# The last pass of the final norm, on ScalarE and GpSimd for four of nine tiles

### Which function is being tuned?

```python
y = y + combine[:, e:e + 1] * (a @ w_e_down[e])        # two experts a row
x = layer_norm(DEEPNORM_ALPHA * x + gate * ffn, ln_ffn_g[l], ln_ffn_b[l])

def layer_norm(x, g, b):
    return (layer_norm_plain(x) * g + b)               # (x - mu) * rsqrt(var + 1e-5)
```

### What does the change do?

For tiles 3, 4, 5 and 6 VectorE leaves out the pass of line 2184. ScalarE multiplies the tile in place by 1/std, after its square of two tiles later, and GpSimd then adds the shift row in place, after its 1/std of two tiles later. Two semaphores are new, and SyncE's store of these tiles waits for GpSimd's.

```diff
--- before.py
+++ after.py
@@ -366,6 +366,7 @@
             ("fin_variance", "fin_first", "fin_rstd", "fin_gained", "fin_ready")]
         s_csq = sem("fin_squares")
         s_cacc, s_yo = sem("fin_sum"), sem("y_out")
+        s_csc, s_cyp = sem("fin_scaled_by_act"), sem("fin_ready_by_pool")
         s_dg, s_gated = sem("weights_on_diagonals"), sem("fin_gated")
         s_go = sem("queue_order")
         s_fill = sem("unused_rows_cleared")
@@ -377,6 +378,7 @@
         pieces = ((0, 4, 3), (4, 8, 11), (8, 9, 16))
         act_parts = ((0, 1, 6), (1, 2, 7), (2, 4, 0))
         N_ACT = len(act_parts)
+        POOL_LAST = (3, 4, 5, 6)
 
         def width(s):
             _, i, tl, _, _ = groups[s]
@@ -860,7 +862,10 @@
 
             for t in range(TILES):
                 r = rows_of(t)
-                sp.wait_ge(s_cy, t + 1)
+                if t in POOL_LAST:
+                    sp.wait_ge(s_cyp, POOL_LAST.index(t) + 1)
+                else:
+                    sp.wait_ge(s_cy, t + 1 - sum(u < t for u in POOL_LAST))
                 dst = y_prompt[0, t * P:t * P + r, :] if t < LAST else y_sample[0]
                 sp.dma_start(dst, ya[t][0:r]).then_inc(s_yo, 16)
 
@@ -1684,6 +1689,10 @@
                     act.wait_ge(s_cve, v + 1)
                     A(yc[v][0:r], ya[v][0:r], ACT.Square, bias=fin_nm[0:r, v:v + 1],
                       accum_out=fin_sq[0:r, v:v + 1]).then_inc(s_csq, 1)
+                u = v - 2
+                if u in POOL_LAST:
+                    act.wait_ge(s_cg, u + 1)
+                    A(ya[u], ya[u], ACT.Copy, scale=ln_rstd[:, u:u + 1]).then_inc(s_csc, 1)
 
 
         @block.vector
@@ -2181,7 +2190,8 @@
                     dve.wait_ge(s_cnm, v + 1)
                     x = ya[v][0:r]
                     done(STT(x, x, fin_nm[0:r, v:v + 1], rows8[0:r, 2], ALU.add, ALU.mult), s_cg, v + 1)
-                    STT(x, x, ln_rstd[0:r, v:v + 1], rows8[0:r, 3], ALU.mult, ALU.add).then_inc(s_cy, 1)
+                    if v not in POOL_LAST:
+                        STT(x, x, ln_rstd[0:r, v:v + 1], rows8[0:r, 3], ALU.mult, ALU.add).then_inc(s_cy, 1)
 
 
         @block.gpsimd
@@ -2318,6 +2328,10 @@
                     pool.wait_ge(s_csq, v + 1)
                     step(G.tensor_scalar(fin_sq[0:r, c], fin_sq[0:r, c], 1.0 / D, EPS, ALU.mult, ALU.add))
                     G.tensor_tensor(ln_rstd[0:r, c], fin_sq[0:r, c], mhalf[0:r, 0:1], ALU.pow).then_inc(s_cnm, 1)
+                    u = v - 2
+                    if u in POOL_LAST:
+                        pool.wait_ge(s_csc, POOL_LAST.index(u) + 1)
+                        G.tensor_tensor(ya[u], ya[u], rows8[:, 3], ALU.add).then_inc(s_cyp, 1)
 
 
 def launch_shapes():
```

### Where does the old version spend its time?

One profiled execution on the slowest core, in us unless ns is written; L12 is line 12 of the kernel. 1 busy time (PEld: TensorE's weight loads), 2 busy tenths in 40 slices (PEclk: granted clock), 3 DMA queues, 4 the chain that ended last, 5 costly groups with the idle time before them and its releaser, 6 DMA issues.

```text
span 1338.9 us, 20793 instructions
## 1 busy us (share of the span) xinstructions
PE 1272.6 (95%) x7657; PEld 1003.9 (75%) x7658; DVE 747.7 (56%) x1032; ACT 552.8 (41%) x783; POOL 279.7 (21%) x431
## 2 busy tenths in 40 slices
PE   4999999999999999999999989999999999999994
PEld 2788887998788756666788868888888888888851
DVE  5745233324512066767778874449986332458648
ACT  0512023232213166556534254447875423357522
POOL 0144310002200066666322210000000000000053
PEclk9999999899999999999999999999999999999997
DMA  9954320102111271211433479669999251659764
GB/s 334 342 196 141 119 71 20 44 1 80 63 48 37 55 216 34 64 33 33 161 118 127 174 267 383 222 220 390 398 399 370 98 198 56 243 183 400 283 242 162
DMA packets 140523, 235.09 MB, mean 176 GB/s; under 512 B 58016, under 2 KB 60712, under 8 KB 140456
## 3 DMA queue, kind: packets, MB, share of 16 engines
q1 hardware_dynamic: 130088, 196.91, 41.4%
q0 software_dynamic: 6496, 23.60, 5.1%
q10 hardware_dynamic: 3872, 13.67, 2.5%
HBM read 198.47 MB, written 35.68 MB: 175 GB/s over the span
## 4 chain that ended last, share of the span: by engine, by line
PE 69%; DVE 5%; POOL 4%; issue 3%; ACT 1%; DMA 1%; POOLq 0%; ACTq 0%; DVEq 0%
PE psum L878 63%; POOL arena L2245 3%; PE psum L1107 2%; PE psum L1316 2%; PE psum L1322 1%; DVE arena L2184 1%; DVE arena L2183 1%; DVE arena L2176 1%; PE psum L1210 1%; DVE arena L2175 1%; PE psum L992 0%; DMA arena<-expert_rows,smalls 0%; PE psum L1004 0%; PE psum L1115 0%; POOL arena L2239 0%
## 5 line engine op out<-in xcount | busy, mean ns | idle before, releaser
L878 PE MATMUL psum<-arena 128*64 128x128 f32 (+10 forms) x1924 | 173.0, 323 | 22.1 <-DMA arena<-in_w_ada_mix 15.0
L878 PEld LDWEIGHTS psum<-arena 128*64 128x64 f32 (+5 forms) x1924 | 96.6, 134 | 95.8 <-issue 66.5
L878 PE MATMUL psum<-win_high,x_high 128*128 128x512 f32 x416 | 165.7, 399 | 1.1 <-DVE win_low L1842 1.1
L878 PE MATMUL psum<-high,h_high 128*128 128x512 f32 x416 | 161.9, 389 | 2.5 <-DVE h_low L2130 2.5
L878 PE MATMUL psum<-high,h_low 128*128 128x512 f32 x416 | 161.9, 389 | 0.0
L878 PE MATMUL psum<-win_low,x_high 128*128 128x512 f32 (+1 forms) x416 | 161.5, 391 | 0.0
L878 PE MATMUL psum<-win_high,x_low 128*128 128x512 f32 x384 | 149.8, 390 | 0.0
L2125 DVE TENSOR_TENSOR low_even<-raw_even,high 128x2048 fp32r<-128x2048 f32 x48 | 107.9, 2286 | 37.2 <-ACT high L1618 36.7
L2125 DVE TENSOR_TENSOR low_odd<-raw_odd,high 128x2048 fp32r<-128x2048 f32 x48 | 107.8, 2286 | 37.2 <-ACT high L1618 37.2
L1952 DVE TENSOR_TENSOR_SCAN arena<-arena,psum 128x512 f32<-128x512 f32 (+3 forms) x112 | 108.4, 1004 | 19.5 <-ACT arena L1562 19.4
L2245 POOL TENSOR_TENSOR arena<-arena 128x512 f32<-128x512 f32 (+4 forms) x116 | 97.0, 836 | 9.3
(11 more groups left out here) (286 smaller groups left out, 2280.2 us busy)
## 6 DMA issues: line engine op xcount, KB each, us to landing
raw_even<-in_w_e_gate SPq DMA_DIRECT2D x8, 2048.0 KB, 10.8
raw_even<-in_w_e_up SPq DMA_DIRECT2D x8, 2048.0 KB, 16.9
raw_even<-in_w_e_down SPq DMA_DIRECT2D x8, 2048.0 KB, 15.5
raw_odd<-in_w_e_gate SPq DMA_DIRECT2D x8, 2048.0 KB, 10.4
raw_odd<-in_w_e_up SPq DMA_DIRECT2D x8, 2048.0 KB, 16.7
raw_odd<-in_w_e_down SPq DMA_DIRECT2D x8, 2048.0 KB, 15.6
win<-in_w_in SPq DMA_DIRECT2D x7, 2048.0 KB, 8.6
expert_rows<-arena ACTq DMA_DIRECT2D x26, 512.0 KB, 6.3
```

The source lines that it names most:

```text
L878: pe_last[0] = nc.tensor.matmul(*x, **y)
```

### How fast was the old version?

| | us |
|---|---|
| median of 3 runs (1341.24 to 1345.72) | 1341.89 |
| the profiled execution | 1340.75 |
| its span | 1338.9 |
| busy in the span: TensorE matmul | 1272.6 |
| VectorE (DVE) | 747.7 |
| ScalarE (ACT) | 552.8 |
| GpSimd (POOL) | 279.7 |

### What did the forecast say?

VectorE's work per tile was taken to bound the kernel's end. Four shift passes saved 5.2 us, each addition cost VectorE 1.7 to 2.1 us, net 1.6 to 3.2 us lost: 1344.3 us, between 1338.8 and 1347.2.

### Did it help?

New time over old: 1.0042, so close to no change.

The kernel with the change takes 1346.25 us, the median of 20 runs (1343.73 to 1350.8), against 1340.94 us of 20 runs before (1337.22 to 1345.72): a ratio of 1.0042, with a 95% interval of 1.0033 to 1.0050. The change makes the kernel slower, by 4.4 to 6.7 us. The profiled execution took 1346.37 us, its span is 1344.5 us.

A forecast was written before the change was run, and what follows sets the result against it.

The forecast's parts named there:

- VectorE sets the end: In the last 41 us the chain of waits runs through VectorE almost without gap, so its work per tile sets the end.
- ScalarE's scaling is hidden, and the additions find little shelter: Final stage: ScalarE idles between its squares; its result arrives about when VectorE leaves its PSUM pass, the only long single-SBUF-input one.
- Each shift pass saves 1.30 us, 5.2 us in all: Four shift passes leave VectorE, 1.28 us each, about 1.30 with the step to the next instruction: 5.2 us on the chain.
- An addition of 1024 columns takes 2.1 to 2.6 us: Estimated length of each of GpSimd's four 128x1024 additions, both inputs in SBUF: 2.1 to 2.6 us.
- GpSimd and VectorE keep each other out: VectorE passes with two SBUF inputs and GpSimd's reads exclude each other; earlier, VectorE lost 1.9 us of GpSimd's 2.33.
- VectorE loses 0.8 of an addition: In the final stage VectorE loses a 0.8 share of each GpSimd addition, 1.7 to 2.1 us.
- Four equal additions: The four tiles' additions were priced alike: net 0.4 to 0.8 us lost per tile, 1.6 to 3.2 us over four.
- The sum: Final stage: 5.2 us saved, 1.7 to 2.1 us lost per addition, net 1.6 to 3.2 us lost; 1344.3 us.
- The class called likeliest: Whole kernel within 0.3% of the time before, chance 0.63; faster by over 0.3% had 0.11, slower 0.26.
- The way to slower that was named: Additions, made to wait as well, hold VectorE up 3.2 us each, four times 1.9 us net: 1349.5 us.

The follow-up runs named there:

- the second, 1.0023: The changed kernel, unedited, timed once more beside the kernel before: 1344.84 us against 1342.23 us, a ratio of 1.0023 (1.0011 to 1.0035).

### Why the prediction held its range, and where its sum was short

The main cause of the slowdown: while GpSimd adds the shift row to a tile, reading two tensors in SBUF for 2.34 us, VectorE's pass with two SBUF inputs that comes up stands still. Four additions hold VectorE up by 9.0 us, and the four passes that it no longer makes give back 4.8 us. With the additions alone taken out the final stage falls from 46.07 to 37.07 us and the kernel to 1337.2 us, under the 1342.2 us of the kernel before timed beside it.

- **VectorE sets the end: right.** The chain of waits runs through VectorE to its last pass, before and after, and with the additions gone the whole 4.8 us came off the stage.
- **ScalarE's scaling is hidden, and the additions find little shelter: right.** With ScalarE's scaling in place and the additions taken out VectorE lost nothing. Three of the four additions began 0.02 to 0.04 us ahead of VectorE's residual pass, which reads two tensors in SBUF, just as its gating pass, with one input from PSUM, was over.
- **Each shift pass saves 1.30 us, 5.2 us in all: a little too much.** A pass is recorded as 1.28 us, but the next instruction starts before its record ends: from the shift pass's start to the next pass's start are 1.20 us. The four saved 4.80 us, as the two traces and the kernel without the additions agree. The saving should have been read from the distance of starts, not from a duration with a gap added.
- **An addition of 1024 columns takes 2.1 to 2.6 us: right.** Each of the four took 2.33 or 2.34 us. The Trainium skill, page "GPSIMD Engine Reference", section "Performance versus the Vector engine", gives 4497 ns for an addition of 2048 float32 columns; half of that, an estimate, is 2.25 us, near the trace's 2.34.
- **GpSimd and VectorE keep each other out: right as a mechanism.** The same residual pass took 3.39 us beside the addition and 1.22 us without it. Beside 2.4 us of GpSimd clears, which read nothing, it also took 1.22 us, and so did the gating pass, which takes one input from PSUM, beside an addition. So GpSimd's being busy is not enough; the clears lack the reading, and the adding, which no run separates from it. The Trainium skill, page "SBUF — State Buffer", section "Who interferes with whom", states that a VectorE instruction with two SBUF inputs contends with a GpSimd instruction that reads SBUF, not with one that only writes it; these runs agree with both halves, 3.39 us beside the addition and 1.22 us beside the clears.
- **VectorE loses 0.8 of an addition: the step that failed.** The share came from a run of eight VectorE passes beside two GpSimd passes. Here VectorE lost nearly all that was left of the addition when its pass came up: 2.17 us of 2.31 us, and, where the addition had begun in the gating pass, 1.42 of 1.55 us. What it kept was about 0.14 us at either length, so a share was the wrong form. That a fixed amount was read as a share may be the reason for the 0.8, but this was not tried by itself. Three additions cost 2.17 us each, against 1.7 to 2.1 forecast.
- **Four equal additions: not quite.** The last one meets no gating pass before it. VectorE's shift pass had started 0.34 us ahead of it, took 3.76 us in place of 1.28 us all the same, and set the next pass back by 2.48 us, more than the addition's own 2.33 us.
- **The sum.** Forecast: four times 0.4 to 0.8 us lost, 1.6 to 3.2 us, 1344.3 us and most likely within 0.3%. Measured in the stage: three times 2.17 and one 2.48 us lost, 4.80 us saved, 4.2 us slower, and 4.4 to 6.7 us by the first timing of the whole. The loss in the stage is outside the forecast of 1.6 to 3.2 us: the saving was 8% too large (5.2 for 4.8 us) and the cost, 6.8 to 8.4 us for 9.0 us, 7 to 24% too small, and the result is the small difference of the two. The time, 1346.25 us, lies in the range of 1338.8 to 1347.2 us, in part by luck: the forecast counted from 1341.89 us, the 20 runs of the kernel before gave 1340.94 us, and the same ratio of 1.0042 on 1341.89 us would have been 1347.5 us. The class called likeliest, within 0.3%, was the wrong one by this timing; the second, 1.0023, lies within it.
- **The way to slower that was named, additions stretched to hold VectorE for 3.2 us each, did not come.** The addition took 2.34 us beside VectorE's waiting pass, as it did where its first 0.79 us lay beside the gating pass, and cost 2.17 to 2.48 us.

### What carries over to other kernels?

Moving a pass from VectorE to GpSimd pays only if GpSimd's reading falls beside VectorE passes that do not read two SBUF tensors: price it as GpSimd's whole duration, less what lies beside a pass with an input from PSUM, and compare that with the distance of starts that VectorE saves. Here an addition of 2.34 us cost VectorE 2.17 to 2.48 us, and 1.42 us where 0.79 us of it lay beside a gating pass, against 1.20 us saved: nowhere in these runs did a tile pay. Fewer than four tiles were not run. What moved to ScalarE alone cost VectorE nothing: with the additions taken out the stage is 4.80 us shorter than before, four times 1.20 us.

### What did the runs show that was not expected?

By their recorded starts, a VectorE pass that starts first can lose to a GpSimd addition that starts after it. In the changed kernel the shift pass at 1334.95 us started 0.34 us ahead of the last addition (1335.29 to 1337.62 us) and still took 3.76 us, to 1.09 us after the addition's end. GpSimd's one-column 1/std was running beside its start, until 1335.32 us, but by itself it held nothing up. Without the additions the same shift pass starts beside the same 1/std and takes 1.28 us, as that kernel's timeline of 1296 to 1350 us shows:

```profile
1324.37 1.41 POOL L2330 TENSOR_TENSOR smalls<-smalls 64x1 f32<-64x1 f32 x1
1325.42 1.28 DVE L2194 SCALAR_TENSOR_TENSOR arena<-arena,smalls 128x1024 f32<-128x1024 f32 x1
```

Where VectorE kept all its shift passes and the additions ran beside them, it happened once more: a pass that started 0.46 us ahead of the last addition took 3.88 us in place of 1.28 us. Why the pass did not get in ahead of the addition was not tried.

The hold works the other way too. GpSimd's one-column 1/std takes 0.54 to 0.57 us when it starts in the gating pass or between VectorE's long passes, and 1.41 or 1.42 us when it starts 0.3 us into a long pass with two SBUF inputs: beside the changed kernel's gain pass of 1333.63 us it ran from 1333.90 to 1335.32 us, 0.4 us past that pass's end.
